# Projections of a two-layer decoder step: 536 tokens as 512 + 24 instead of 268 + 268

**Trace summary.** One profiled execution on the slowest core, in us unless ns is written; L12 is line 12 of the kernel. 1 busy time (PEld: TensorE's weight loads), 2 busy tenths in 40 slices (PEclk: granted clock), 3 DMA queues, 4 the chain that ended last, 5 costly groups with the idle time before them and its releaser, 6 DMA issues.

```text
span 2043.6 us, 38373 instructions
## 1 busy us (share of the span) xinstructions
PE 1955.5 (96%) x14973; PEld 1836.9 (90%) x14973; DVE 833.4 (41%) x1478; ACT 643.8 (32%) x1158; POOL 687.5 (34%) x304
## 2 busy tenths in 40 slices
PE   6999999999999998999899999999999999989996
PEld 6998998899889987999879989988998899879996
DVE  5375337525742565200252355054406522650004
ACT  6232223222322323311243253333324432442122
POOL 2332333223223321554314223422342333225451
PEclk8999999999999999999999999998999999979998
DMA  5654245424533452533233443435344424543322
GB/s 182 205 155 145 73 118 160 126 86 134 159 98 93 132 158 84 169 93 93 76 105 96 145 145 104 118 116 170 84 125 145 143 75 136 179 156 99 96 83 84
DMA packets 357435, 252.53 MB, mean 124 GB/s; under 512 B 15135, under 2 KB 324784, under 8 KB 356720
## 3 DMA queue, kind: packets, MB, share of 16 engines
q1 hardware_dynamic: 316364, 186.75, 31.6%
q10 hardware_dynamic: 40900, 63.42, 9.2%
HBM read 213.62 MB, written 36.96 MB: 123 GB/s over the span
## 4 chain that ended last, share of the span: by engine, by line
PE 76%; DVE 10%; issue 6%; ACT 3%; SPq 2%; DMA 1%; POOL 1%; ACTq 0%; DVEq 0%; POOLq 0%
PE proj L998 64%; PE scratch L998 8%; PE score L998 2%; PE scratch L1001 2%; DVE kv L1524 1%; SPq L459 1%; SPq L467 1%; DVE probw L1552 1%; DVE xlo L1396 1%; DVE ek L1795 1%; ACT ek L864 1%; POOL wlo L555 1%; DMA wraw<-in_w_in 1%; DVE mix L1708 1%; DVE tz L1385 0%
## 5 line engine op out<-in xcount | busy, mean ns | idle before, releaser
L998 PE MATMUL proj<-xhi,wlo 128*128 128x268 f32 x4096 | 1198.3, 293 | 14.2 <-DVE xlo L1396 6.2
L998 PE MATMUL proj<-xlo,whi 128*128 128x268 f32 x4096 | 1187.2, 290 | 0.0
L998 PE MATMUL proj<-xhi,whi 128*128 128x268 f32 x4096 | 1186.8, 290 | 0.0
L555 POOL TENSOR_TENSOR wlo<-wraw,whi 128x1024 fp32r<-128x1024 f32 x258 | 633.9, 2467 | 1113.6 <-ACT whi L621 1113.6
L998 PEld LDWEIGHTS proj<-xhi,wlo 128*128 128x128 f32 x4096 | 787.2, 192 | 33.8 <-issue 23.5
L998 PEld LDWEIGHTS proj<-xlo,whi 128*128 128x128 f32 x4096 | 786.6, 192 | 0.8
L998 PEld LDWEIGHTS proj<-xhi,whi 128*128 128x128 f32 x4096 | 783.5, 191 | 0.0
L621 ACT ACTIVATE whi<-wraw 128x1024 fp32r<-128x1024 f32 x258 | 265.3, 1047 | 378.9 <-PE proj L998 263.6
L1703 DVE TENSOR_SCALAR mix<-proj,cols 128x536 f32 x32 | 24.8, 776 | 340.1 <-ACT te L627 178.2
L1385 DVE TENSOR_TENSOR tz<-proj,rstd 128x536 f32<-128x536 f32 x72 | 51.4, 714 | 251.0 <-PE proj L998 249.9
L730 ACT ACTIVATE probw<-score,small 128x128 f32<-128x128 f32 (+3 forms) x64 | 33.2, 524 | 170.6 <-DVE small L1475 170.6
(11 more groups left out here) (267 smaller groups left out, 1745.7 us busy)
## 6 DMA issues: line engine op xcount, KB each, us to landing
wraw<-in_w_in SPq DMA_DIRECT2D x192, 512.0 KB, 4.0
wraw<-in_w_out SPq DMA_DIRECT2D x64, 512.0 KB, 3.9
kv<-in_cache_k SPq DMA_DIRECT2D x128, 128.0 KB, 2.3
kv<-in_cache_v SPq DMA_DIRECT2D x128, 128.0 KB, 2.3
sst<-in_state_gla ACTq DMA_DIRECT2D x32, 512.0 KB, 4.9
out<-sst ACTq DMA_DIRECT2D x32, 512.0 KB, 3.6
hbuf<-h_residual ACTq DMA_DIRECT2D x2, 4288.0 KB, 14.3
vb<-v_sample_rows ACTq DMA_DIRECT2D x32, 256.0 KB, 5.4
```

The costliest lines, as they stand in the source:

```text
L555: pool.tensor_tensor(wlo[:, slot, :, 0:width], wraw[:, kc, :, 0:width], whi[:, slot, :, 0:width].bitcast(F32), ALU.subtract).then_inc(s_lo, 1)
L998: return pe.matmul(out, lhsT, rhs, start=start, stop=stop, skip_group_check=True)
```

**Timings so far.**

| what | value |
|---|---|
| profiled execution | 2045.53 us, span 2043.6 us |
| PE busy | 1955.5 us (96%), 14973 instructions |
| PEld (weight loads, overlapping PE) busy | 1836.9 us (90%) |
| VectorE, ScalarE, GpSimd busy | 833.4 us (41%), 643.8 us (32%), 687.5 us (34%) |
| mean granted TensorE clock | 0.971 |
| chain that ended last | PE 76%, DVE 10%, issue 6%, ACT 3%; PE proj L998 alone 64% |
| projection products, three groups of 4096 | 293, 290 and 290 ns mean duration of one |
| TensorE idle ahead of the projection products | 14.2 us in the span |
| weight loads wraw<-in_w_in | 192 loads of 512 KB, 4.0 us from issue to landing |

**Task.**

```
def rms_norm(x, g): ...                      # fp32
# layer 0
z = rms_norm(h, pre_g) @ w_in                # 2048 x 6144
u, pool_gate, q, k, v, attn_gate = split(z)
mix = concat([pool_mixer(u) * silu(pool_gate), diff_attention(q, k, v) * silu(attn_gate)])
h = h + rms_norm(mix @ w_out, post_g)        # 2048 x 2048
# layer 1
z = rms_norm(h, pre_g) @ w_in                # 2048 x 6160
q, k, v, gate, lr = split(z)
o = gated_linear_attention(q, k, v, log_sigmoid(lr @ wa2 + ba))
h = h + rms_norm(rms_norm(o) * silu(gate) @ w_out, post_g)
```

**Change tried.** The first 512 tokens of a tile become one product per part and feature block, 512 columns wide, in bank 0 of `proj[par]`. The last 24 tokens are computed apart. They are the stationary operand (`xtail`, 24 columns, fp32), the raw weights are the moving one (128 columns), and the 16 feature blocks are spread over four column groups, whose four partial sums lie in partitions 0, 32, 64 and 96 of a part of bank 1. ScalarE copies the partial sums to SBUF, and one product with a 0/1 matrix (`stack`) adds them and turns them round into the 24 columns behind the 512, where the evacuation reads all 536. The tail of tile n + 1 runs in the middle of tile n, and the loads of raw weights wait for it too. The first tile of each projection takes its tail from `whi` and `wlo` in place of the raw weights, and the first tile of the heads keeps three fp32r products for its 24 tokens.

```diff
@@ SyncE, load of raw weights
                 sp.wait_ge(s_lo, 2 * n + kc + 1)
+                sp.wait_ge(s_rawread, 2 * n + kc + 1)
                 sp.dma_start(wraw[:, kc, :, 0:width], src).then_inc(s_raw[kc], 16)
@@ ScalarE
+            def copy_parts(n, par, first=0):
+
+                act.wait_ge(*((s_parts, first) if first else (s_rawread, 2 * n + 4)))
+                act.copy(parts[:], parts_of(par)).then_inc(s_pcopy, 1)
...
                     split(n0 + tile, s % 2, tile % 2)
+                    if s % 2 and not (last and s == 23):
+                        copy_parts(n0 + tile, tile % 2)
@@ TensorE
+            MAIN = slice(0, TT * P)
+
+            def products(out, slot, k, kt, x, start, stop):
+
+                matmul(out, wlo[:, slot, k, :], xhi[:, kt, x], start=start, stop=False)
+                matmul(out, whi[:, slot, k, :], xlo[:, kt, x], start=False, stop=False)
+                return matmul(out, whi[:, slot, k, :], xhi[:, kt, x], start=False, stop=stop)
+
+            def tail_parts(par, kc, weights, start=True, stop=True):
+
+                for k in range(HC):
+                    kt, j = kc * HC + k, k % 4
+                    last = matmul(parts_of(par)[32 * j:32 * j + TB, :], xtail[:, kt, :], weights[:, k, :],
+                                  start=start and kt < 4, stop=stop and kt >= KT - 4)
+                return last
+
+            def tail_from_raw(n, par):
+
+                for kc in range(2):
+                    pe.wait_ge(s_raw[kc], n * 16 + 16)
+                    last = tail_parts(par, kc, wraw[:, kc])
+                    if kc == 0:
+                        last.then_inc(s_rawread, 1)
+                last.then_inc(s_rawread, raw_halves_after(n))
+
+            def tail_sum(n, par):
+
+                pe.wait_ge(s_pcopy, tail_count(n))
+                return matmul(proj[par][:, 1, 0:TB], parts[:], stack)
+
             def chunk(n, par, kc):
 
                 if kc == 0:
                     pe.wait_ge(s_evac, n + 1)
+                else:
+                    pe.wait_ge(s_evac, n + 2)
+                    tail_sum(n, par)
+                    if n + 1 not in FIRST_TILES + (N_LR, N_OUT1 + KT):
+                        tail_from_raw(n + 1, 1 - par)
                 pe.wait_ge(s_lo, 2 * n + kc + 3)
-                slot = 2 * par + kc
-                for a in range(2):
-                    for k in range(HC):
-                        x = slice(a * TH, (a + 1) * TH)
-                        kt = kc * HC + k
-                        out = proj[par][:, a, 0:TH]
-                        matmul(out, wlo[:, slot, k, :], xhi[:, kt, x], start=kt == 0, stop=False)
-                        matmul(out, whi[:, slot, k, :], xlo[:, kt, x], start=False, stop=False)
-                        last = matmul(out, whi[:, slot, k, :], xhi[:, kt, x], start=False, stop=kt == KT - 1)
+                for k in range(HC):
+                    kt = kc * HC + k
+                    last = products(proj[par][:, 0, :], 2 * par + kc, k, kt, MAIN, kt == 0, kt == KT - 1)
...
                 if kc == 1:
                     last.then_inc(s_tile, 1)
@@ VectorE, evacuation of a tile
-                src = proj[par][:, :, 0:TH]
+                src = tile_out(par)
```

More of the change, by code:

```diff
@@ L114, with tail_count, raw_halves_after @@
 N_OUT1 = N_HEAD + len(HEAD_TILES) * GH
+FIRST_TILES = (0, N_OUT0, N_OUT1)
+def tail_count(n):
+    return n + 1 if n < N_LR else n - 1
+def raw_halves_after(n):
+    return 1 + (4 if n + 1 == N_LR else 2 if n + 1 in FIRST_TILES else 0)
 X_SPLIT = {"in0": 0, "out0": KT, "in1": 2 * KT, "out1": 3 * KT}
@@ L147, in constants @@
         tail[r, 50 + r % 2] = 1.0
-    both = np.concatenate([ident, np.ones((P, P))], 1)
+    stack = (np.arange(P)[:, None] % 32 == np.arange(TB)[None, :]).astype(float)
+    both = np.concatenate([ident, np.ones((P, P)), stack], 1)
     first = np.concatenate([causal, rot, cos, sin, tail], 1)
@@ L186, in build @@
         stat = sb("stat", [P, 32])
-        ident, ones = both[:, 0:P], both[:, P:2 * P]
+        xtail = sb("xtail", [P, KT, TB])
+        parts = sb("parts", [P, P])
+        ident, ones, stack = both[:, 0:P], both[:, P:2 * P], both[:, 2 * P:2 * P + TB]
         tzf = tz[:].rearrange("p a t -> p (a t)")
@@ L207, in build @@
         s_tile = sem("s_tile")
+        s_xtail, s_rawread = sem("s_xtail"), sem("s_rawread")
+        s_parts, s_pcopy = sem("s_parts"), sem("s_pcopy")
         s_evac = sem("s_evac")
@@ L386, in build, with tile_out, parts_of @@
         score2 = score[:].rearrange("p (b n) -> p b n", b=2)
+        def tile_out(par):
+            return proj[par][:].rearrange("p b n -> p (b n)")[:, 0:T].rearrange("p (a t) -> p a t", a=2)
+        def parts_of(par):
+            return proj[par][:, 1, P:2 * P]
         sq_of = [tzf, tef]
@@ L811, in out_proj @@
                 n = n0 + 2 * i + par
+                k = par if isinstance(i, int) and i == 0 else None
+                if k == 1:
+                    copy_parts(n, (n0 + 1) % 2)
                 if not last:
@@ L814, in out_proj @@
                         split(n + 1, kc, (n0 + par + 1) % 2, RANK if narrow else P)
+                if k == 0:
+                    copy_parts(n, n0 % 2, first=2 if n0 < N_LR else 3)
+                elif not (last or narrow):
+                    copy_parts(n + 1, (n0 + par + 1) % 2)
                 act.wait_ge(s_tile, n + 3)
-                square(r, par, 2 * i + par, proj[(n0 + par) % 2][:, :, 0:TH])
+                square(r, par, 2 * i + par, tile_out((n0 + par) % 2))
             def out_stage(r, n0, narrow):
@@ L908, in head @@
                     split(n0 + tile, c % 2, (tile + 1) % 2)
+                    if c % 2 and not (last_head and c == 23):
+                        copy_parts(n0 + tile, (tile + 1) % 2)
                     if c == 2: decay_logs(0)
@@ L1006, in chunk @@
                     pe.wait_ge(s_evac, n + 1)
-                pe.wait_ge(s_lo, 2 * n + kc + 3)
-                slot = 2 * par + kc
-                for a in range(2):
-                    for k in range(HC):
-                        x = slice(a * TH, (a + 1) * TH)
-                        kt = kc * HC + k
-                        out = proj[par][:, a, 0:TH]
-                        matmul(out, wlo[:, slot, k, :], xhi[:, kt, x], start=kt == 0, stop=False)
-                        matmul(out, whi[:, slot, k, :], xlo[:, kt, x], start=False, stop=False)
-                        last = matmul(out, whi[:, slot, k, :], xhi[:, kt, x], start=False, stop=kt == KT - 1)
+                else:
[3 more added lines that the diff above has]
+                        tail_from_raw(n + 1, 1 - par)
+                pe.wait_ge(s_lo, 2 * n + kc + 3)
+                for k in range(HC):
+                    kt = kc * HC + k
+                    last = products(proj[par][:, 0, :], 2 * par + kc, k, kt, MAIN, kt == 0, kt == KT - 1)
+                    if kc == 0 and k == 1:
+                        if n - 1 in FIRST_TILES:
+                            tail_sum(n - 1, 1 - par).then_inc(s_tile, 1)
+                        if n - 1 in FIRST_TILES or n - 1 == N_HEAD:
+                            if n - 1 == N_HEAD:
+                                pe.wait_ge(s_xtail, 3)
+                            tail_from_raw(n, par)
                 if kc == 1:
@@ L1027, in first_tile @@
                     pe.wait_ge(s_x, X_SPLIT[stage] + i + 1)
[L1028 to L1035, removed]
+                    products(proj[par][:, 0, :], 2 * par + kc, k, kt, MAIN, i == 0, i == KT - 1)
+                pe.wait_ge(s_xtail, {"in0": 1, "out0": 2, "out1": 4}[stage])
+                for half, weights in enumerate((whi, wlo)):
+                    for kc in range(2):
+                        last = tail_parts(par, kc, weights[:, 2 * par + kc].bitcast(F32), half == 0, half == 1)
+                last.then_inc(s_parts, 1)
             def sum_squares(r):
@@ L1253, in _ @@
                 for a in range(2):
[L1254 to L1257, removed]
+                    x, out = ((MAIN, proj[1][:, 0, :]), (slice(TT * P, T), proj[1][:, 1, 0:TB]))[a]
+                    last = products(out, 2 + w[0], w[1], k, x, k == 0, k == KT - 1)
             last.then_inc(s_tile, 1)
@@ L1399, in x_lo, with x_tail, first_parts @@
                                                  in1=xhi[:, k, :].bitcast(F32), op0=ALU.mult, op1=ALU.subtract).then_inc(s_x, 1)
+            def x_tail(gain=None):
+                src = mix[:, :, TT * P:T]
+                if gain is None:
+                    dve.tensor_copy(xtail[:], src).then_inc(s_xtail, 1)
+                else:
+                    dve.tensor_tensor(xtail[:], src, cols[:, gain:gain + KT][:, :, None].to_broadcast([P, KT, TB]), ALU.mult).then_inc(s_xtail, 1)
+            def first_parts():
+                dve.wait_ge(s_parts, 1)
+                dve.tensor_copy(parts[:], parts_of(0)).then_inc(s_pcopy, 1)
             dve.sem_inc(s_evac, 2)
+            dve.sem_inc(s_rawread, 4)
```

(8 more changed lines are left out.)

**Estimate beforehand.** TensorE, busy 96% of the span, was taken as the bound. Per tile 11.85 against 11.8 us, about 10 us over 127 tiles, plus 20 us for stalls and first tiles, gave 2078 us, range 2015 to 2135.

**Effect.** Run time went up by 5.1%.

The changed kernel took 2148.84 us (median; 2146.72 to 2153.34) against 2046.67 us for the kernel before on the same chip: a ratio of 1.0507, 95% interval 1.0492 to 1.0521, or 102 us slower. The forecast was 2078 us, in a range of 2015 to 2135.

The account below looks back on a forecast made before the run.

Parts of the forecast that it names:

- the direction: Whole kernel: predicted slower, 2078 us; chances 0.60 slower, 0.08 within 0.2%, 0.32 faster by over 0.2%.
- 0.220 us for a wide product: 512-column products: one column per 2.4 GHz cycle plus a few ns for weights, 10.55 us a tile; called likelier.
- TensorE's own work per tile decides: All tiles: TensorE is busy 96% of the span, so its time per tile counts unless new waits arise.
- the price that was turned down: 512-column products: same price per column as the 268-column ones, 0.235 us each, 11.3 us a tile.
- the return: After each tile's fp32 group: going back to the wide products costs about 0.1 us.
- the 20 allowed for waits and first tiles: Raw weights and evacuation due half a tile earlier, plus first tiles: 20 us added for stalls.
- The prediction's own sum: TensorE per tile: 10.55 + 1.0 + 0.2 + 0.1 = 11.85 against 11.8 us, about 10 us over 127 tiles.
- The tail: 24 tokens as 16 fp32 products on four column groups: 1.0 us a tile, 1.4 if weight loads set the pace.
- 0.2 us for the sum: Summing product of each tile: two short records of under 0.1 us, 0.2 us.
- the other side: Faster kernel: weight loads wholly hidden (0.215 us a product, 10.3 a tile), tail 0.9 us, no wait; about 2015 us; chance 0.32.

**Why the direction was right and the size wrong.**

**Main cause.** The kernel is slower because TensorE, 96% busy already, got more work: its busy time grew by 87.3 of the 102 us. Joining two products saves only the fixed part of one, 4 ns, while the 24 tokens taken out of the products come back as a path of their own that costs about twice what was saved. On one undisturbed tile:

| term of a tile | us |
|---|---|
| 96 products of 268 columns, before (0.1231 us each; 0.1241 in another stage) | 11.8 (11.9) |
| 48 products of 512 columns, after (0.2316 us each) | 11.1 |
| 16 fp32 tail products on four column groups | 1.01 |
| summing product | 0.22 |
| return to the wide products | 0.10 |
| sum after, measured from middle to middle | 12.45 |

The saving is 0.70 us: 48 x 4.0 ns = 0.19 for fewer products, and 48 x 24 x 0.444 ns = 0.51 for fewer columns. The price is 1.33 us. Whole runs say the same. With only the wide products and no tail at all the kernel took 1977.0 us, 71 us less than before; sums, copies, waits and the first tiles' tails brought it to 2026.7 us; the tail products in the other 120 tiles brought it to 2148.8 us, 122 us more.

The two traces account for all 87.3 us, when the time from each product's start to the next one's is added up (to its own end where TensorE then idles):

| products | before, us | after, us |
|---|---|---|
| wide products of the 128 tiles | 1569.0 | 1475.7 |
| tail products (7.1 of it in the three first tiles) | 0 | 137.4 |
| summing products | 0 | 31.5 |
| all others, with the 24 columns of the heads' first tile | 386.2 | 397.9 |

**The step that failed: 0.220 us for a wide product.** The prediction had two prices for 512 columns, 0.235 us by columns and about 0.220 us at one column per cycle of 2.4 GHz plus a few ns, and took the second, because part of the 0.123 us looked fixed. Measured were 0.2316 us, 0.0116 us more; over the 6144 wide products that is 71 us, as much as the whole miss of 2148.8 - 2078. That TensorE's own work per tile decides was right; this price of it was not. With one width in the rows, the split into a fixed part and a part per column was a guess. At a column per cycle of 2.4 GHz, 11 ns of the 0.123 us would be fixed; three widths (256, 268 and 512 columns) show 4. The direct test agrees: with each wide product cut into two of 256 columns, 6144 products more, the kernel took 26 us longer, 4.3 ns a product. The guess was also not carried through: 11 ns on top of 0.213 are 0.225 us and not 0.220, which alone makes 29 of the 71 us. And the range did not cover the price that was turned down: at 0.235 us the same sum gives some 2170 us, past its upper end of 2135.

The other terms missed by less and partly cancelled. In the sums over the whole traces the wide products saved 93 us, where the prediction's prices (1.25 us a tile, less 0.10 for the return) make 146 over 127 tiles; tail and sums cost 169 us against 152; all other products cost 12 us more, and the idle time was 5 us under the 20 allowed for waits and first tiles. The prediction's own sum, 11.85 against 11.8 us a tile, is 6 us over 127 tiles and not 10.

**The direction was partly luck.** Of the 31 us forecast, 20 were waits and first tiles, and TensorE's own work per tile only 10. In the run TensorE's work is 87 of 102 us. That TensorE's work would rise at all hung, in the prediction, on a difference of 0.05 us a tile.

The Trainium skill ("TensorE: Matmul & The Clock Gate", "Back-to-back issue gap") gives a warm gap of N/2.4 + 2.5 ns for an isolated product, and about 131 ns at 512 columns for a stream of weight loads and products. The formula works out, as an estimate, to 215.8 ns for 512 columns and 114.2 for 268. The traces differ from both: a stream of weight loads and fp32r products took 231.6 and 123.1 ns, at a granted clock of 1.00. By the formula a pair of 268 columns would cost 12.5 ns more than one product of 512; here it costs 14.6 ns more (2 x 123.1 - 231.6). So the formula gets the saving nearly right and the level 7% too low, and the 131 ns do not hold for these products.

**The tail was priced rightly for one tile.** 1.0 us was estimated by halving a run of 16 column-group products with 256 columns, and 1.01 us came out; 0.2 us for the sum became 0.22, and 0.1 us for the return 0.10. In the trace the products on different column groups overlap: 32 records start within 1.01 us, 32 ns apart, though records of 128 columns on the whole array started 111 ns apart in the kernel before (8 records in 0.89 us). The Trainium skill ("TensorE: Matmul & The Clock Gate", "Part 3: Packing small matmuls — row/col tiling") says that products in different tiles of the array run concurrently, and the trace agrees, with these 32 against 111 ns.

**The waits were right in size, hardly in cause.** The prediction added 20 us for raw weights and evacuations that are due half a tile earlier, and for the first tiles. With the changed kernel's waits alone on the old products the kernel took 2061.7 us, 13 us over the kernel before, and TensorE's time not busy grew by 15 us in the changed kernel. But only 3.1 of these 15 us are waits for raw weights and none is listed for an evacuation; 6.2 stand ahead of small products that wait for ScalarE, and what lengthened those stays open.

**Why the other side did not come.** For a faster kernel the wide products would have had to take 0.215 us. Then the changed tile would be 10.3 + 1.33 = 11.65 us, 0.17 us under the old one (96 x 0.1231 = 11.82) or 22 us over 127 tiles, and 15 us of new idle time would have taken most of that: even that case had little to win.

**What to carry to other kernels.**

A matmul's price must be known at two widths before a change of width can be priced: here 268 columns at 0.1231 us allowed anything from 0.22 to 0.235 us for 512, and 92 us of kernel time lay between the two. A range should hold the result of each price that the text leaves open. Where TensorE is busy for the whole span, a part taken out of its products is only a gain if its new path costs TensorE less than the columns did; here 24 of 536 columns were worth 0.51 us a tile (and fewer products another 0.19), and the second path cost 1.33. Packing into column groups hid most of the tail's streaming, and still did not make up for that.

**What the hardware showed that was not expected.**

- A fp32r product with 128 rows and 128 output features costs 0.444 ns a column and 4.0 ns more, measured at 256, 268 and 512 columns, at a granted clock of 1.00. At 2.4 GHz a column per cycle would be 0.417 ns; the 7% between them grow with the width, so the change of weights, once per product, does not explain them. They show at the higher clock level alone: at a granted clock of 0.50 a product of 512 columns took 0.4275 us (8 starts from 1687.33 to 1690.75 us in the changed kernel) and one of 268 columns 0.2231 us (16 starts from 1414.37 to 1417.94 us in the kernel before), which is one column per cycle of 1.2 GHz (0.4267 and 0.2233 us) with nothing added. What causes them was not tried.
- With the whole tail gone, TensorE's idle time grew by 18 us (88.1 to 106.1) although no wait was added, and 84.5 us of saved work became 66.5 us of span (2043.6 - 1977.1). In the list of TensorE's waits the largest growth is ahead of products that wait for VectorE: for `oT` 8.5 us became 13.6, and for `xlo` 7.8 became 11.7. A faster TensorE runs into the engines that feed it.
